# A hybrid decoder block on eight cores: other transfers first, a ring of weight tiles with a list for each slot, and C powers on DVE

**Profiler page.** One profiled execution on the slowest core, in us unless ns is written; L12 is line 12 of the kernel. 1 busy time (PEld: TensorE's weight loads), 2 busy tenths in 40 slices (PEclk: granted clock), 3 DMA queues, 4 the chain that ended last, 5 costly groups with the idle time before them and its releaser, 6 DMA issues.

```text
span 1946.8 us, 24555 instructions; the slowest of 8 cores (1924.2 to 1946.8 us)
## 1 busy us (share of the span) xinstructions
PE 1758.6 (90%) x8880; PEld 851.8 (44%) x8880; DVE 687.1 (35%) x1306; ACT 408.8 (21%) x727; POOL 322.0 (17%) x461
## 2 busy tenths in 40 slices
PE   1456999999979979899889999999999999999996
PEld 0233554544434534455444444444444444444442
DVE  2857456468414332333450000133200001331048
ACT  2234535456212202020260000000000000000012
POOL 3634045356301221310000000000000000000000
PEclk9658999999989989899989999999999999999998
DMA  9979866176897685673347434422176343222533
GB/s 201 213 161 214 182 125 115 45 131 115 196 154 133 125 152 108 109 159 144 65 75 135 84 70 82 77 60 49 22 130 119 65 87 65 55 43 44 104 92 151
DMA packets 42389, 216.85 MB, mean 111 GB/s; under 512 B 19600, under 2 KB 19856, under 8 KB 24864
## 3 DMA queue, kind: packets, MB, share of 16 engines
q0 software_dynamic: 16880, 177.28, 49.8%
q1 hardware_dynamic: 25392, 38.01, 5.9%
HBM read 360.57 MB, written 13.11 MB: 192 GB/s over the span
## 4 chain that ended last, share of the span: by engine, by line
PE 79%; DMA 8%; DVE 5%; issue 3%; ACT 3%; SPq 1%; POOL 0%; DVEq 0%; ACTq 0%; POOLq 0%
PE bank L1121 30%; PE bank L1136 15%; PE bank L951 6%; PE bank L959 6%; PE bank L1064 5%; PE bank L828 4%; PE bank L836 3%; PE bank L749 3%; DMA ring<-w_qk 2%; DMA wgu<-w_gu 2%; PE bank L1023 2%; SPq L460 1%; DMA identb<-ident 1%; ACT junk L1150 1%; DMA ring<-w_u 1%
## 5 line engine op out<-in xcount | busy, mean ns | idle before, releaser
L1121 PE MATMUL bank<-h2T,wgu 128*128 128x512 bf16 x2816 | 612.2, 381 | 3.5 <-DMA wgu<-w_gu 3.5
L1121 PEld LDWEIGHTS bank<-h2T,wgu 128*128 128x128 bf16 x2816 | 276.4, 98 | 338.5 <-issue 8.9
L1807 DVE TENSOR_TENSOR act<-bank,sgb 128x512 bf16<-128x512 f32 x88 | 60.8, 691 | 550.6 <-PE bank L1121 550.6
L1136 PE MATMUL bank<-wd,act 128*128 128x512 bf16 x1152 | 249.0, 379 | 0.0
L1399 ACT ACTIVATE sgb<-bank 128x512 bf16<-128x512 f32 x88 | 52.5, 597 | 801.7 <-PE bank L1121 801.7
L1136 PEld LDWEIGHTS bank<-wd,act 128*128 128x128 bf16 x1152 | 112.7, 98 | 135.9
L706 POOL DMA_DIRECT2D wgu<-w_gu x44 | 23.2, 528 | 747.1 <-PE bank L1121 674.8
L951 PE MATMUL bank<-hm,ring 128*128 128x512 bf16 x512 | 116.6, 388 | 20.9 <-DMA ring<-w_qk 20.9
L1814 DVE TENSOR_TENSOR dt<-bank,g2bc 128x512 f32<-128x512 f32 x96 | 66.3, 691 | 175.5 <-PE bank L1136 173.7
L836 PE MATMUL bank<-ring,hp 128*128 128x512 bf16 x512 | 115.8, 379 | 0.0
L959 PE MATMUL bank<-ring,hm 128*128 128x512 bf16 x512 | 115.1, 379 | 0.0
(11 more groups left out here) (212 smaller groups left out, 1809.1 us busy)
## 6 DMA issues: line engine op xcount, KB each, us to landing
ring<-w_ada POOLq DMA_DIRECT2D x24, 2048.0 KB, 24.5
wgu<-w_gu POOLq DMA_DIRECT2D x44, 1024.0 KB, 8.9
wd<-w_dn POOLq DMA_DIRECT2D x8, 2304.0 KB, 17.2
xs<-xp POOLq DMA_DIRECT2D x8, 1024.0 KB, 31.0
ring<-w_kv POOLq DMA_DIRECT2D x4, 2048.0 KB, 27.7
ring<-w_qk POOLq DMA_DIRECT2D x4, 2048.0 KB, 17.3
ring<-w_vg POOLq DMA_DIRECT2D x4, 2048.0 KB, 31.5
ring<-w_out POOLq DMA_DIRECT2D x4, 2048.0 KB, 19.0
```

The source lines that it names most:

```text
L1121: ins = e.matmul(t.b[i % 8][:], t.wgu[f % 3][:, j, kc, :], t.h2T[kc][:, g * 512:(g + 1) * 512], start=(kc == 0), stop=(kc == 15))
L1136: ins = e.matmul(t.b[i % 8][:], t.act[fi][:, tt * 128:(tt + 1) * 128], w[:, fi, :], start=(fi == 0), stop=(fi == n - 1))
L1807: e.tensor_tensor(t.act[q // 2][:, (q % 2) * 512:(q % 2) * 512 + 512], t.b[ffn_index(part, 2 * q + 1) % 8][:], t.sgb[k % 2][:], op=ALU.mul ...
```

**Starting point.**

| what | value |
|---|---|
| time, median of 3 | 1951.9 us (1946.82 to 1953.45) |
| profiled execution | 1948.21 us, span 1946.8 us on the slowest core |
| TensorE busy | 1758.6 us (90%) |
| VectorE (DVE) busy | 687.1 us (35%) |
| ScalarE (ACT) busy | 408.8 us (21%) |
| GpSimd (POOL) busy | 322.0 us (17%) |
| TensorE busy by slice of 48.7 us, first twelve slices, tenths | 1 4 5 6 9 9 9 9 9 9 9 9 |
| DVE, the same slices | 2 8 5 7 4 5 6 4 6 8 4 1 |
| POOL, the same slices | 3 6 3 4 0 4 5 3 5 6 3 0 |
| DMA engines, the same slices | 9 9 7 9 8 6 6 1 7 6 8 9 |

**Computes.**

```python
mod = (silu(c) @ w_ada + b_ada)                   # sh1, sc1, g1, sh2, sc2, g2
h = rms_norm(x, norm1_w) * (1 + sc1) + sh1
q, k, v, g, u = split(h @ w_in)                   # 4 x 1024 columns, u 1024
ret_out = silu(g) * head_group_norm(retention(rotary(q), rotary(k), v))
lam_bar = exp(lam * dt)                           # S5: 64 groups, 64 complex states
b_bar = ((lam_bar - 1) / lam) * B
states = scan(states * lam_bar + b_bar @ u)
ssm = gelu(Re(C @ states) + D * u)
ssm_out = ssm * sigmoid(ssm @ w_glu + b_glu)
x = x + g1 * (concat(ret_out, ssm_out) @ w_out)
h = rms_norm(x, norm2_w) * (1 + sc2) + sh2
gate, up = split(h @ w_gate_up)
x = x + g2 * ((silu(gate) * up) @ w_down)
return rms_norm(x, final_norm_w)
```

**Change tried.** Lambda, the table and the identity become the first transfers of Pool's queue (lambda and the table were SP's). Each ring slot gets a list of tiles of its own; a tile waits for the one before it in its slot's list. Several A tiles stand elsewhere in PROJ, and the points at which Pool issues loads are written out. The C powers go from Pool to DVE, with eight CLb buffers in place of four and two pairs of Bst in place of one; there are four token buffers in place of five. In the output projection the first sixteen tiles go column group by column group, the residual rows are fetched in order, half of them before the last VG tile, and WO 2 and 3 are issued behind them.

```diff
+RING = (
+    [("A", 0), ("A", 3), ("A", 6), ("A", 8), ("A", 9), ("U", 1), ("KV", 3), ("A", 16), ("GLU", 0), ("A", 19), ("QK", 2), ("A", 22), ("VG", 3), ("WO", 2)],
+    [("A", 1), ("A", 4), ("A", 7), ("KV", 0), ("A", 10), ("A", 11), ("A", 12), ("KV", 2), ("QK", 0), ("A", 17), ("QK", 1), ("A", 20), ("VG", 2), ("A", 23), ("WO", 0), ("WO", 3)],
+    [("A", 2), ("A", 5), ("U", 0), ("KV", 1), ("A", 13), ("A", 14), ("A", 15), ("VG", 0), ("A", 18), ("VG", 1), ("A", 21), ("QK", 3), ("WO", 1)])
+PROJ = (run("U", 0, 16) + run("A", 8, 1) + run("KV", 0, 6) + run("A", 9, 1) + run("KV", 6, 6)
+        + run("U", 16, 4) + run("A", 10, 1) + run("U", 20, 6) + run("A", 11, 1) + run("U", 26, 6) + run("A", 12, 1)
+        + run("KV", 12, 10) + run("A", 13, 1) + run("KV", 22, 5) + run("A", 14, 1) + run("KV", 27, 5) + run("A", 15, 1)
+        + run("QK", 0, 8) + run("VG", 0, 4) + run("A", 16, 1) + run("VG", 4, 4) + run("A", 17, 1) + run("GLU", 0, 16) + run("A", 18, 1)
+        + run("QK", 8, 8) + run("A", 19, 1) + run("VG", 8, 8) + run("A", 20, 1) + run("QK", 16, 8) + run("A", 21, 1)
+        + run("VG", 16, 8) + run("A", 22, 1) + run("QK", 24, 8) + run("A", 23, 1) + run("VG", 24, 8)
...
+LOADS = {("A", 8): [("A", 9), ("KV", 1)], ("KV", 6): [("U", 1)], ("KV", 8): [("A", 10)], ("U", 20): [("A", 11)], ("U", 26): [("A", 12)],
+         ("KV", 12): [("KV", 2)], ("KV", 16): [("A", 13)], ("KV", 18): [("KV", 3)], ("KV", 22): [("A", 14)], ("KV", 24): [("QK", 0)], ("KV", 27): [("A", 15)]}
...
+def wo_tile(w):
+
+    return (w % 8, w // 8) if w < 16 else ((w - 16) // 2, 2 + w % 2)
...
# sp_program
-    e.wait_ge(s.pe_vg, 32)
-    for tt in (0, 1, 2, 4, 5, 6, 7, 3):
+    for tt in range(8):
...
+        if tt == 4:
+            e.wait_ge(s.pe_vg, 32)
...
# pool_program
+    e.dma_start(out=t.lam[:], in_=d.lam[:]).then_inc(s.d_lam, 16)
+    e.dma_start(out=t.tab[:], in_=d.tab[:]).then_inc(s.d_tab, 16)
+    e.dma_start(out=t.identb[:], in_=d.ident[:]).then_inc(s.d_identb, 16)
     e.dma_start(out=t.bc[:], in_=d.bc[:]).then_inc(s.d_bc, 16)
-    tokens(0)
-    load(0)
-    e.dma_start(out=t.identb[:], in_=d.ident[:]).then_inc(s.d_identb, 16)
-    tokens(1); load(1)
+    tokens(0); load("A", 0)
+    tokens(1); load("A", 1)
     e.dma_start(out=t.Dd[:], in_=d.Ddiag[:]).then_inc(s.d_Dd, 16)
...
+    tokens(2); load("A", 2)
+    tokens(3)
+    load("A", 3); tokens(4)
+    load("A", 4); tokens(5)
+    load("A", 5); tokens(6)
+    load("A", 6); tokens(7)
+    load("A", 7)
+    load("U", 0)
...
+    load("WO", 1); load("WO", 0)
     gate(3, 0); gate(3, 1)
-    load(q)
+
+    e.wait_ge(s.d_xres[7], 16)
+    load("WO", 2); load("WO", 3)
...
# pe_program
-    normed(0); ada(None, 0)
-    normed(1); ada(None, 1)
+    ada(None, 0); normed(0)
+    ada(None, 1); normed(1)
     s5_matrices(0)
-    normed(2); ada(None, 2)
+    normed(2)
     s5_matrices(1)
...
# dve_program; c_powers is Pool's function, with the buffer t.CLb[cc]
+        pb(e.tensor_tensor(x[:], C(t.Cre), W(t.PWre), op=ALU.mult))
+        pb(e.tensor_tensor(y[:], C(t.Cim), W(t.PWim), op=ALU.mult)); pb.sync()
+        e.tensor_tensor(t.CLb[cc][:, 0], x[:], y[:], op=ALU.subtract).then_inc(s.clb, 1)
+        e.wait_ge(s.clb, 2 * cc + 1)
+        pb(e.tensor_tensor(x[:], C(t.Crn), W(t.PWim), op=ALU.mult))
+        pb(e.tensor_tensor(y[:], C(t.Cim), W(t.PWre), op=ALU.mult)); pb.sync()
+        e.tensor_tensor(t.CLb[cc][:, 1], x[:], y[:], op=ALU.subtract).then_inc(s.clb, 1)
...
-    normed(1); ada(0)
-    b_powers(0)
-    ada(1); normed(2)
-    b_powers(1)
-    ada(2); normed(3); normed(4)
...
+    ada(0); normed(1)
+    b_powers(0); c_powers(0)
+    ada(1)
+    b_powers(1); c_powers(1)
+    normed(2)
+    b_powers(2); c_powers(2)
+    ada(2); normed(3)
```

More of the change, by code:

```diff
@@ L23 @@
 ADA = [(s, c) for c in range(4) for s in (1, 0)] + [(s, c) for s in (4, 3, 2, 5) for c in range(4)]
-RING = [("A", a) for a in range(8)] + [
[4 rows of a table removed]
-SLOT = {tile: q for q, tile in enumerate(RING)}
+RING = (
[3 rows of a table added]
+SLOT = {tile: i for i, tiles in enumerate(RING) for tile in tiles}
+TURN = {tile: n for tiles in RING for n, tile in enumerate(tiles)}
 class Names:
@@ L126, in place @@
     t.pb = [m(f"pb{i}", [128, 4, 9, 16]) for i in range(2)]
-    t.Bst = [m(f"Bst{r}", [128, 4, 8, 16], BF16) for r in range(2)]
+    t.Bst = [[m(f"Bst{r}{i}", [128, 4, 8, 16], BF16) for r in range(2)] for i in range(1)]
     t.CLb = [m(f"CLb{i}", [128, 2, 4, 9, 16], BF16) for i in range(2)]
@@ L132, in place @@
     m = Map(nc, zone + 32768)
-    t.CLb += [m(f"CLb{i}", [128, 2, 4, 9, 16], BF16) for i in range(2, 4)]
+    t.CLb += [m(f"CLb{i}", [128, 2, 4, 9, 16], BF16) for i in range(2, 8)]
+    t.Bst.append([m(f"Bst{r}1", [128, 4, 8, 16], BF16) for r in range(2)])
     t.w1o += [m(f"w1o{i}", [128, 1024], BF16) for i in range(2, 4)]; t.ko += [m(f"ko{i}", [16, 8, 128], BF16) for i in range(2, 4)]
-    m = Map(nc, zone + 49152)
-    t.xs += [m(f"xs{i}", [128, D]) for i in range(3, 5)]
+    assert m.at <= zone + 57344
+    t.xs.append(Map(nc, zone + 57344)("xs3", [128, D]))
     m = Map(nc, y)
@@ L186, in place_ffn @@
 def place_ffn(nc, t, fixb, ring, x, y, heads):
-    wo = [ring + 16384 * (SLOT["WO", i] % 3) for i in range(3)]
+    wo = [ring + 16384 * (SLOT["WO", i]) for i in range(3)]
     tail = Map(nc, heads + 16384)
@@ L228 @@
 SEM_NAMES = (
-    "d_tab d_identb d_lam d_bc d_Dd d_iota d_us d_rp d_fnw d_kq d_g1 d_g2 "
+    "d_tab d_identb d_lam d_bc d_cls d_Dd d_iota d_us d_rp d_fnw d_kq d_g1 d_g2 "
     "condb crep pe_ada ada vchain p_dve p_act n1_sq n1_sr n1_rs n1_xn n1_tr n1_h n1_hv modp modm moda "
@@ L256, in slots @@
         return [nc.alloc_semaphore(f"{name}{i}") for i in range(k)]
-    s.d_ring = slots("d_ring", 3); s.d_xs = slots("d_xs", 5); s.d_xm = slots("d_xm", 4); s.d_st = slots("d_st", 4); s.d_w1 = slots("d_w1", 2); s.d_ct = slots("d_ct", 2)
+    s.d_ring = slots("d_ring", 3); s.d_xs = slots("d_xs", 4); s.d_xm = slots("d_xm", 4); s.d_st = slots("d_st", 4); s.d_w1 = slots("d_w1", 2); s.d_ct = slots("d_ct", 2)
     s.d_xres = slots("d_xres", 8); s.d_q = slots("d_q", 1)
@@ L277, in sync, with consumed @@
             self.eng.wait_ge(self.sem, self.n)
-def consumed(s, q):
-    kind, i = RING[q]
+def consumed(s, kind, i):
     if kind == "A":
@@ L294, in consumed @@
         return s.pe_glu, 16
-    return s.pe_wo, 16 * (i // 2) + 15 + i % 2
+    return s.pe_wo, (8, 16, 31, 32)[i]
 def landed(e, s, kind, i):
-    q = SLOT[kind, i]
-    e.wait_ge(s.d_ring[q % 3], 16 * (q // 3 + 1))
-    return q % 3
+    e.wait_ge(s.d_ring[SLOT[kind, i]], 16 * (TURN[kind, i] + 1))
+    return SLOT[kind, i]
 def run(kind, first, n):
     return [(kind, first + i) for i in range(n)]
[L312 to L316, removed]
+PROJ = (run("U", 0, 16) + run("A", 8, 1) + run("KV", 0, 6) + run("A", 9, 1) + run("KV", 6, 6)
[4 more added lines that the diff above has]
+        + run("VG", 16, 8) + run("A", 22, 1) + run("QK", 24, 8) + run("A", 23, 1) + run("VG", 24, 8)
         + run("WO", 0, 32))
@@ L319 @@
 MAIN = PLACE["QK", 0]
-ADA_QK = ((13,), (17,), (20,), (23,))
-ADA_VG = ((14, 15), (18, 19), (21, 22), ())
+ADA_QK = ((), (19,), (21,), (23,))
+ADA_VG = ((17,), (20,), (22,), ())
 def proj_free(e, s, r):
@@ L356, in token_tile @@
 def token_tile(t, i):
-    return t.xs[i % 5] if i < 8 else t.xm[i % 4]
+    return t.xs[i % 4] if i < 8 else t.xm[i % 4]
 def token_sem(s, i):
-    return s.d_xs[i % 5] if i < 8 else s.d_xm[i % 4]
+    return s.d_xs[i % 4] if i < 8 else s.d_xm[i % 4]
 def tokens_landed(e, s, i):
-    e.wait_ge(token_sem(s, i), 16 * (i // 5 + 1 if i < 8 else (i - 8) // 4 + 1))
+    e.wait_ge(token_sem(s, i), 16 * (i // 4 + 1 if i < 8 else (i - 8) // 4 + 1))
 def stored(e, s):
     for i in range(4):
-        e.wait_ge(s.d_st[i], 96)
+        e.wait_ge(s.d_st[i], 64)
+    e.wait_ge(s.d_cls, 128)
 def normed_out(e, s, j):
@@ L392 @@
 STEPS = (run("A", 8, 1) + kv(0, 1, 3, 4, 6, 7, 9, 10) + run("U", 16, 14),
-         run("U", 31, 1) + kv(12, 13, 14, 16, 17, 18, 20, 21, 22, 24, 25, 26, 28, 29, 30, 31) + run("A", 12, 1) + run("QK", 0, 5))
+         run("U", 31, 1) + kv(12, 13, 14, 16, 17, 18, 20, 21, 22, 24, 25, 26, 28, 29, 30, 31) + run("QK", 0, 6))
 STEP = {PLACE[tile]: (half, n - 1) for half, tiles in enumerate(STEPS) for n, tile in enumerate(tiles)}
@@ L399, in s5_slot @@
     return STEP.get(r, (None, None))
-LOADS = {("U", 15): (11, 12), ("KV", 7): (13, 14), ("U", 31): (16,), ("KV", 15): (15, 17), ("KV", 23): (19, 18), ("KV", 31): (20, 21)}
+LOADS = {("A", 8): [("A", 9), ("KV", 1)], ("KV", 6): [("U", 1)], ("KV", 8): [("A", 10)], ("U", 20): [("A", 11)], ("U", 26): [("A", 12)],
+         ("KV", 12): [("KV", 2)], ("KV", 16): [("A", 13)], ("KV", 18): [("KV", 3)], ("KV", 22): [("A", 14)], ("KV", 24): [("QK", 0)], ("KV", 27): [("A", 15)]}
 PIECES = [(b, 128 * b, min(512, 1024 - 128 * b)) for b in range(8)] + [(b, 128 * b + 512, 512 - 128 * b) for b in range(4)]
@@ L433, in sp_program @@
     e = nc.sync
```

(137 more changed lines are left out.)

**Predicted.** Bound by a DVE chain to about 226 us, then by TensorE, which loses time waiting for weight tiles, to about 960. About 10 us from the first stage plus net 26 (32 less 6) gives 1916 us, range 1897 to 1940.

**After the run.** Faster: a run takes 1.1% less time than it did.

The changed kernel is faster by 1.1%, which is little but clear of the noise: the ratio of its time to the time before is 0.9886 (95% interval 0.9855 to 0.9917), some 22 us of 1951.9. The undisturbed executions took 1926.10 and 1929.46 us; two others of the four, in which a die ran at a lower clock, are left out of the ratio. The profiled execution took 1926.10 us with a span of 1925.0.

What follows compares the result with a forecast made beforehand.

Steps and rivals of the forecast that it cites:

- 32 us of the 39: Behind the first stage: of TensorE's 39.3 us of waits for QK, GLU and output weights, 32 us go.
- eight were forecast: Weight ring, new order: each tile is issued about eight tiles of 3.45 us ahead of its use.
- about 10 us gained in the first stage: First stage: DVE's earlier start 20, DVE time back 12, waiting filled 15, less 37 of C powers: about 10 us gained.
- 36 us as estimated: DVE, first stage: over 48 C operations of 576 elements at an estimated 0.78 us each, 37 us in all.
- where I had put 12: DVE, first stage: with Pool idle, DVE's own operations get faster and about 12 us come back.
- about 6 of new waits: TensorE behind the first stage: about 6 us of new waits, at the third KV tile and the residual rows.
- The third KV tile: KV stage: this tile, issued only three or four tiles ahead, shares in about 6 us of new waits.
- the residual rows, needed one per tile: Residual rows: now needed one per tile, they share in about 6 us of new waits.
- The way to slower: C powers wholly on the chain (37 against 20), ring waits only move to KV and output projection: 1967 us; slower 0.07.

**Why the prediction was half right.**

The prediction was 1916 us, a gain of 36: 10 us in the first stage, 32 us of vanished ring waits, 6 us of new waits. The direction held, and the measured 1926 and 1929 us lie in the range of 1897 to 1940; the gain was 22 us.

**Main cause: the order of the weight tiles behind the first stage.** With the new order of tiles, their load points and the new order of the output projection alone, on the old first stage, the kernel's ratio to the time before was 0.9895 (0.9863 to 0.9926); with the new first stage alone it was 1.0005 (0.9995 to 1.0016); with both 0.9886. In the trace the waits for QK weights (20.9 us) and GLU weights (10.8 us) went to zero, 31.7 us, and the head stage (first QK matmul to last VG matmul) became 32.5 us shorter beyond the tiles that moved out of it. This term, "32 us of the 39", was right, and so was its mechanism. Before, the third QK tile was issued at 682.4 us, and TensorE, ready at 688.7, waited for it until 699.6 (start, us, what, wait):

```profile
699.57 5.76 PE L951 MATMUL bank<-hm,ring 128*128 128x512 bf16 x18 [10.86 <-DMA ring<-w_qk]
```

Changed, the same tile was issued at 656.3 us and first used at 690.9, 34.6 us or ten tiles later (eight were forecast), without a wait. How much of the gain each part of the new order carries (lists, places of A tiles, load points, output projection) was not tried.

**The step that failed: "about 10 us gained in the first stage".** It gave about 1 us, taken up to the last copy into hm, the normed and transposed own tokens. The arithmetic on DVE was even better than forecast: the 48 C operations took 36 us as estimated, and DVE's busy time in the first 225 us (nine windows of 25 us, slowest core of each) still fell from 134.0 to 130.5 us, so 134.0 + 36.3 - 130.5, some 40 us, came back when Pool fell silent, where I had put 12. The large operations (B products and norms) gave 14 of them; 25 came from operations of 32 elements per partition or fewer, of which the forecast named none. The own tokens were issued at 140.1 us in place of 174.6, and the first work on them started at 169.1 in place of 184.0 (medians of the cores).

But I took the issue of the own tokens for the end of the stage. hm may be written only when all stores of the S5 matrices have landed. That wait cost next to nothing before (0.5 us at most on any core), since the own tokens themselves came no sooner; in the changed kernel it took 12.4 to 14.2 us on every core, and hm was first written at 188.4 in place of 191.1.

Two stretches show what became of it. The kernel before, from 100 to 200 us (stretch, us, busy PE, PEld, DVE, ACT, POOL with instructions, granted clock, DMA share, GB/s):

```profile
100.00:125.00 25.00, 14.86 (x96) 7.95 (x96) 15.29 (x23) 8.64 (x12) 10.16 (x9) 0.61 0.81 180
125.00:150.00 25.00, 14.67 (x96) 7.88 (x96) 14.91 (x24) 9.37 (x12) 9.88 (x8) 0.66 0.69 135
150.00:175.00 25.00, 15.16 (x93) 8.82 (x94) 19.09 (x27) 9.14 (x13) 14.01 (x12) 0.66 1.01 163
175.00:200.00 25.00, 21.99 (x154) 11.57 (x152) 14.58 (x42) 13.81 (x18) 3.45 (x7) 1.00 0.99 295
```

The changed kernel:

```profile
100.00:125.00 25.00, 17.95 (x94) 8.71 (x96) 21.39 (x39) 10.44 (x14) 0.53 (x1) 0.57 1.02 199
125.00:150.00 25.00, 16.14 (x119) 8.66 (x118) 15.78 (x40) 9.69 (x13) 2.63 (x5) 0.84 1.00 193
150.00:175.00 25.00, 11.47 (x35) 4.19 (x34) 7.25 (x23) 3.56 (x5) 0.00 (x0) 0.67 1.00 239
175.00:200.00 25.00, 12.72 (x82) 7.02 (x85) 4.69 (x7) 8.28 (x11) 1.59 (x3) 0.73 0.55 179
```

Before, the DMA engines had gaps (0.81 and 0.69) in which stores got through; after, they are full from 25 to 175 us. What the queues moved from 140 to 176 us in the changed kernel (q0 carries Pool's transfers, q1 SP's stores; packets, MB, share):

```profile
q0 software_dynamic: 678, 6.73, 91.1%
q1 hardware_dynamic: 678, 1.24, 9.4%
```

The two queues moved the same number of packets, here and in the stretches before (460 and 462 from 75 to 100 us, 368 and 367 from 100 to 125, 254 and 257 from 125 to 140), and a store's packets are small, 1.8 KB against 9.9 KB. So the stores got 1.24 MB in 36 us, 34 GB/s. Eight blocks of 0.59 MB need 137 us at that rate; the first was issued at 50.1 us and the last landed at 190.8. Equal counts from 75 us on fit a store queue that always had work waiting, so whatever was saved ahead of that, it ended when it ended. The chain of work that ended last reaches the last store through a modulation tile (A) that took 45.6 us to land (from 90.7 us); by the same counts I expect nothing from an earlier landing of that tile alone, but that was not tried. In the kernel before, from 140 to 182 us, the stores' queue moved 960 packets against Pool's 428, so it was not held to equal turns there.

The Trainium skill, DMA: Bandwidth & Descriptors, section "Queues, rings and completion order", states that each DMA engine takes turns between the queues that have work, a packet at a time, and that SP and ACT own a queue each; the equal counts agree. Two further kernels bear it out. With only lambda, the table and the identity moved ahead in the kernel before, DVE started 18 us earlier, the engines were full, the last store took 29.5 us, hm was first written at 188.9 and the ratio was 1.0004 (0.9985 to 1.0022). With two of the three stores of each block issued by ACT, a queue with turns of its own, hm was first written at 181.8 in place of 188.4 and the time went to 0.9858 of before; there the arrival of the own tokens ended the wait, at 175.6 us in place of 169.1. So the stage has two limits close together, the stores' turns and the arrival of the own tokens, and in full DMA engines what one gains the other in part loses.

**The step that was too small: "about 6 of new waits".** The KV stage (last copy into hm to first QK matmul) grew by 14 us beyond the three A tiles that moved into it. On the slowest core TensorE waits there 6.3 us for the third KV tile, 5.7 us for the S5 matrices T read back from DRAM and 2.3 us for an A tile, 14.3 in all, against 2.9 us before (2.0 for U weights, 0.9 for T), which is 11 of the 14 us. The third KV tile was named rightly; T was not seen. T is fetched in 64 small transfers, and with more weight tiles in this stage its slowest landing went from 25.4 to 28.7 us. The same waits stand in the kernel with the order of tiles alone (6.2, 6.8 and 1.8 us), so they come with that order. No run took this wait away, so that T's part comes from the denser weight transfers is argued and not shown.

**A term that went the other way in small:** the residual rows, needed one per tile, made no wait of TensorE; the 7.0 us at the output projection are for its first weight tile, issued at 801.5 and landed at 839.7, behind the second one, which is issued first, and beside the residual rows, issued from 801 to 837 us. Which of the two makes it late was not tried. The way to slower, 37 us of C powers against 20 on the chain, was priced at 1967 us; by its own terms it gives 1969, and it did not come, since DVE got more back than the powers cost.

The sum with measured terms, by the medians of the cores in the two profiled executions: 1.4 in the first stage, 32.5 in the head stage, 13.9 lost in the KV stage and 4.2 behind, 1.4 + 32.5 - 13.9 + 4.2 = 24.2 us, against 22 by the ratio; 2.2 of the last term lie in the feed-forward part, which the change doesn't touch. Against the forecast of 36 the first stage gave 9 less and the new waits took 8 more; the 4 behind were not forecast.

**What to carry to other kernels.**

When work ahead of a stage gets faster, list every wait at the stage's entrance, not only the one that ended last in the old profile: a wait that cost nothing (here the stores' landing, from 0.5 to 13 us) can be the next limit, and the denser transfers that the faster work triggers can make it late. Where a store queue of small packets runs beside a full queue of large ones, count the packets of both in that stretch: if they are equal, the stores' rate is the rate of turns. A second queue for the stores brought the stage's end 6.6 us forward here; larger pieces were not tried. A ring of weight tiles is worth its order: issuing each tile earlier took away 31.7 us of waits, at the price of a denser stage elsewhere.

**What the runs showed of the hardware that was not expected.**

- Where two queues had work waiting at full DMA engines, they moved equal numbers of packets, though their packets differed fivefold in size: 678 and 678 in the changed kernel from 140 to 176 us, 714 and 724 with lambda, the table and the identity moved ahead alone. With the stores on two queues, q10 (ACT's) and q1 had less to move than equal turns would have let through in the same stretch:

```profile
q0 software_dynamic: 623, 6.54, 91.6%
q10 hardware_dynamic: 352, 0.59, 4.6%
q1 hardware_dynamic: 145, 0.29, 2.4%
```

- Taking 48 operations off Pool and onto DVE cost DVE nothing: 36 us of new work, 40 us back. Not only the B products (1393 to 685 ns) but the norms too became shorter while Pool was silent (xn of 2048 elements from 1756 to 1286 ns). The smallest operations lost most beside a working Pool; one of 4 elements per partition, before and after:

```profile
L1525 DVE TENSOR_TENSOR sh<-ared,tab_sb 128x4 f32<-128x4 f32 x4 | 7.8, 1945 | 0.4
L1524 DVE TENSOR_TENSOR sh<-ared,tab_sb 128x4 f32<-128x4 f32 x4 | 0.7, 162 | 0.4
```

  The Trainium skill, GPSIMD Engine Reference, section "Key points", states that Pool shares its memory interfaces with VectorE, with contention for operations of two memory inputs or of a two-port mode; the trace agrees for the operations of two inputs (vb, sh), and gives the size; whether the norms run in such a mode no run here shows.
